# Unread TensorE products in the idle times at the norms of a two-block float32 network

### What does this kernel compute?

```python
def rms_norm(x, g):
    xf = x.astype(jnp.float32)
    y = xf * lax.rsqrt(jnp.mean(xf * xf, axis=-1, keepdims=True) + EPS)
    return (y * g.astype(jnp.float32)).astype(x.dtype)
...
    for i in range(DEPTH_2):
        last = i == DEPTH_2 - 1
        kind = i % N_MIXERS
        ...
        mod_l = (silu_c @ w_mod[i] + b_mod[i])[:, None, :]
        ...
        h_l = rms_norm(x_lat, g_norm_mix[i]) * (1.0 + sc1_l) + sh1_l
        ...
        x_lat = x_lat + gt1_l * y_l
        h_l = rms_norm(x_lat, g_norm_mlp[i]) * (1.0 + sc2_l) + sh2_l
        x_lat = x_lat + gt2_l * sq_relu_mlp(h_l, w_mlp_in[i], w_mlp_out[i])
```

```python
    u = jax.nn.silu(layer_norm(u, ln_g, ln_b))
    return u @ w_pw2 + b_pw2
```

### What was edited?

`keep_on(n, out)` makes n float32 products of a 128x128 matrix of ones with a constant of 128x512 into a bank of PSUM whose contents are not read. They wait for nothing and nothing waits for them. There are 45: three behind the first block's last norm but one; two, two and four around the convolution's norm; two at each of the last three heads of the last scan and four ahead of that scan's output; twelve ahead of the norm in front of layer 0; one between the modulation blocks of each of the six norms of layers 0 to 2; four and two behind the two norms of the last layer.

```diff
+    def keep_on(n, out):
+
+        for _ in range(n):
+            mm(out[:, :], ones, cst("restart"), start=True, stop=True)
...
     norm_sum(S)
+    keep_on(3, bank[7])
     for p, n in enumerate((8, 8, 6)):
         stage(n, b.xn1, S, fresh=(p == 0))
...
             beside = slow_unit(b.xn, t) if ahead else iter(())
+            if last_layer and h:
+                keep_on(2, bank[0])
             pe.wait_ge(*R.answered("kdt_ready", "kdt_taken"))
...
             mod_sums(MODU * LAYERS - 1, i, bank[7], 0)
+            keep_on(4, bank[0])
         for k in first_units(b.xn, (t, t), tail=2):
...
         depthwise(7)
+        keep_on(2, bank[2])
         join(7)
...
         mm(bank[5][:, :], ones, b.dw[:, KC - 1, :], start=False, stop=True).then_inc(*R.made("mean_ready"))
+        keep_on(2, bank[2])
         pe.wait_ge(*R.next("stat_read"))
...
                 .then_inc(*R.made("first_summed" if c < KC - 1 else "sum_ready"))
+        keep_on(4, bank[2])
         for _ in first_units(b.xn, (T2, T2)):
...
         if i == LAYERS - 1:
             norm_sum(t)
+            keep_on(2 if which else 4, bank[7])
             if which:
                 return
...
+        if i == 0 and which == 0:
+            keep_on(12, bank[7])
         norm_sum(t, within=block)
-        block(2)
+        block()
+        keep_on(1, bank[7])
+        block()
```

### What does the profiler show before the change?

The page is one execution under the profiler, slowest core; times in us unless marked ns, Lnnn a source line. Parts: engine busy times, 40 slices in busy tenths (PEclk is TensorE's granted clock), DMA queues, the critical chain, the costliest instruction groups (busy, mean ns, idle before and its releaser), DMA issues.

```text
span 3141.6 us, 45274 instructions
## 1 busy us (share of the span) xinstructions
PE 2967.5 (94%) x19566; PEld 2439.9 (78%) x19566; DVE 1563.9 (50%) x2164; ACT 1203.4 (38%) x1682; POOL 307.3 (10%) x288
## 2 busy tenths in 40 slices
PE   8999888997999999999989999999899999898999
PEld 7988878996864777887657788876578888774899
DVE  4467756554446433334775333345744333546554
ACT  3245574444334322323344222343432233424443
POOL 1000001102000111112001011100111111000110
PEclk9999999998999999999999999999999999998999
DMA  7836314453410354223204432241032222223353
GB/s 281 309 129 240 121 68 161 163 187 126 171 54 28 140 190 153 94 94 149 79 30 181 168 140 102 94 152 54 1 148 107 95 94 94 100 103 135 147 182 128
DMA packets 59607, 407.62 MB, mean 130 GB/s; under 512 B 6504, under 2 KB 9832, under 8 KB 11024
## 3 DMA queue, kind: packets, MB, share of 16 engines
q1 hardware_dynamic: 58368, 401.02, 34.9%
q0 software_dynamic: 1040, 3.71, 0.4%
HBM read 403.62 MB, written 1.09 MB: 129 GB/s over the span
## 4 chain that ended last, share of the span: by engine, by line
PE 87%; DVE 6%; ACT 5%; issue 2%; POOL 0%; DMA 0%; DVEq 0%; ACTq 0%; POOLq 0%
PE bank L542 25%; PE bank L543 24%; PE bank L544 24%; PE bank L639 2%; DVE wlo L1850 2%; ACT whi L1222 2%; PE bank L1034 1%; PE bank L980 1%; PE bank L648 1%; PE bank L974 1%; PE bank L984 1%; PE bank L1106 1%; ACT part L1488 1%; PE bank L1122 1%; PE bank L1140 0%
## 5 line engine op out<-in xcount | busy, mean ns | idle before, releaser
L1850 DVE TENSOR_TENSOR wlo<-raw,whi 128x2048 fp32r<-128x2048 f32 x282 | 647.5, 2296 | 420.4 <-ACT whi L1222 420.3
L1222 ACT CAST whi<-raw 128x2048 fp32r<-128x2048 f32 x282 | 536.6, 1903 | 678.4 <-PE bank L544 674.2
L542 PE MATMUL bank<-xnhi,whi 128*128 128x512 f32 (+1 forms) x1776 | 673.6, 379 | 37.1 <-DVE wlo L1850 14.3
L543 PE MATMUL bank<-xnlo,whi 128*128 128x512 f32 (+1 forms) x1776 | 657.5, 370 | 0.0
L544 PE MATMUL bank<-xnhi,wlo 128*128 128x512 f32 (+1 forms) x1776 | 656.2, 369 | 0.0
L542 PEld LDWEIGHTS bank<-xnhi,whi 128*128 128x128 f32 x1776 | 341.7, 192 | 137.9 <-issue 60.6
L544 PEld LDWEIGHTS bank<-xnhi,wlo 128*128 128x128 f32 x1776 | 342.2, 193 | 56.2
L543 PEld LDWEIGHTS bank<-xnlo,whi 128*128 128x128 f32 x1776 | 342.6, 193 | 51.2 <-issue 0.2
L542 PE MATMUL bank<-hidhi,whi 128*128 128x512 f32 (+1 forms) x1024 | 373.0, 364 | 0.0
L543 PE MATMUL bank<-hidlo,whi 128*128 128x512 f32 (+1 forms) x1024 | 371.4, 363 | 0.0
L544 PE MATMUL bank<-hidhi,wlo 128*128 128x512 f32 (+1 forms) x1024 | 371.2, 363 | 0.0
(11 more groups left out here) (321 smaller groups left out, 4171.2 us busy)
## 6 DMA issues: line engine op xcount, KB each, us to landing
raw<-in_wall SPq DMA_DIRECT2D x378, 1024.0 KB, 4.8
x<-in_x SPq DMA_DIRECT2D x2, 1024.0 KB, 7.7
bias<-relative_offsets POOLq DMA_DIRECT2D x2, 768.0 KB, 7.0
x<-relative_offsets POOLq DMA_DIRECT2D x2, 768.0 KB, 9.6
out<-x SPq DMA_DIRECT2D x1, 1024.0 KB, 4.8
vec<-in_vec SPq DMA_DIRECT2D x1, 665.0 KB, 9.7
cst<-in_cst SPq DMA_DIRECT2D x1, 465.0 KB, 10.7
rope<-in_rope POOLq DMA_DIRECT2D x1, 320.0 KB, 3.2
```

Source lines behind the costliest of these rows:

```text
L542: mm(out, wh, xh, start=first, stop=False)
L543: mm(out, wh, xl, start=False, stop=False)
L1222: nc.scalar.copy(b.whi[u % SPL][:], b.raw[pos % RAW][:]).then_inc(*R.made("hi_ready"))
L1850: ttn(b.wlo[u % SPL][:], b.raw[blocks[u] % RAW][:], b.whi[u % SPL][:], ALU.subtract).then_inc(*R.made("lo_ready"))
```

### What were the times without the change?

| | before |
|---|---|
| time, median of 3 runs | 3139.28 us (3137.59 to 3141.0) |
| profiled execution, own time / span | 3143.38 us / 3141.6 us |
| mean granted TensorE clock | 0.971 |
| TensorE products busy | 2967.5 us (94%) |
| TensorE weight loads busy | 2439.9 us (78%) |
| VectorE / ScalarE / GpSimd busy | 1563.9 / 1203.4 / 307.3 us |
| chain that ended last | PE 87%, DVE 6%, ACT 5%, issue 2% |

### What was expected?

The prediction took TensorE to bound the kernel (busy 94%, 87% of the chain of waits). Gains of 19 us less 3.4 made some 15, taken as 13: 3126 us, range 3116 to 3137.

### Faster or slower?

The edit hardly moved the run time (-0.36%).

The changed kernel takes 3130.72 us (median of 11 runs, 3125.4 to 3134.48) against 3140.43 us for the kernel before (11 runs): a ratio of 0.9964 with a 95% interval of 0.9955 to 0.9973, so 0.36% or about 11 us faster by that ratio. The profiled execution took 3125.87 us, with a span of 3124.1 us and a mean granted clock of 0.986 (before: 3143.38, 3141.6 and 0.971).

A forecast was written before the change was run, and what follows sets the result against it.

The forecast's parts named there:

- Cost of one product: Each added product takes 0.86 us at full clock; 45 make 39 us of TensorE work, most falling into idle time.
- Norm ahead of layer 0: Twelve products fit into 14.85 us of idle time; sums and block between fall from 5.71 to about 3 us: 2.5 us.
- The modulated norms' single products: One product in each gap at six norms; the four where the clock fell win back 7.4 us.
- Convolution's norm: At the convolution: wins about 1.5 us in the norm's sums and 2 us in the units behind its 5.04 us gap.
- The last two norms: At the two last norms: the added products win 3.5 us.
- First block's norm: At the first block's norm: paced by GpSimd, so a gain near 0.
- Scan heads: At three scan heads: about 2 us won, since VectorE and ScalarE pace them.
- Products ahead of the last scan's output: Four products where TensorE idled only 0.30 us: 3.4 us lost.
- The rival outcome: Clock already fallen when products begin: 1.7 us each, overrunning their gaps; kernel about 3152 us; slower given 0.07.
- the deduction for clocks that would not hold: Whole sum: some 15 us taken down to 13 us, as some clocks will not hold.

### Why was the prediction right, and where its sum was not?

The prediction said that the products keep TensorE's clock up through idle times that other engines set, that the work behind then runs at full speed, and that this wins some 13 us of 3139 us; it gave 3126 us and a range of 3116 to 3137 us. The kernel takes 3130.72 us, 0.9964 of before (0.9955 to 0.9973). The mechanism and the range held; one term of the sum failed outright and another in part, and that the total still came near is partly luck, as the sum at the end of the list shows.

**The main cause of the gain is the clock granted to TensorE at the end of its idle times.** At the norm ahead of layer 0, the norm's sums and the modulation's block between them took 5.71 us at a granted clock of 0.50 and 2.99 us once twelve products filled most of the 14.85 us ahead of them. Windows of the kernel before, then of the changed kernel, over the same twenty records of TensorE (us; busy of PE, PEld, DVE, ACT, POOL; clock; DMA, GB/s):

```profile
770.00:776.00 6.00, 5.43 (x20) 1.93 (x21) 0.42 (x1) 2.88 (x2) 0.93 (x2) 0.50 0.08 19
```

```profile
770.00:773.00 3.00, 2.91 (x20) 1.20 (x21) 0.42 (x1) 2.40 (x2) 0.45 (x1) 1.00 0.11 33
```

With four instead of twelve, TensorE idled 9.76 us after its last product, the clock was 0.50 again and the stretch took 5.57 us. So work early in the gap did not do; work up to near its end did. Whether a few products placed late would do as well as twelve was not run.

The Trainium skill, page "TensorE: Matmul & The Clock Gate", section "Part 1: The HAM clock gate (the "warmup" mystery)", calls the lower clock the default and says that activity releases it; this case's traces agree, with 0.50 behind the idle 9.76 us and 1.00 where products had filled the gap.

Step by step:

- **Cost of one product (forecast 0.86 us):** 0.89 us at full clock, so 45 of them are 40 us of work.
- **Norm ahead of layer 0 (forecast 2.5 us):** 2.8 us in each of three traces with the twelve products, and it pays by itself.
- **The modulated norms' single products (forecast 7.4 us):** 6.4 us between the two traces. The forecast took all of what the trace of before lost to the lower clock, and the step failed in two ways. One product did not always hold the clock: at layer 1's second norm the changed kernel still ran at 0.50 from 1677.0 to 1680.4 us, and gained 1.3 us instead of 2.2. And the loss itself is partly luck: with only the last layer's products in the kernel, these norms had none, and their stretches were still 4.7 us shorter than in the trace of before. Against that execution the single products win 1.7 us, against the one of before 6.4 us; four traces with these products lie 6.0 to 6.4 us below the trace of before. With only the modulated norms' products the kernel ran at 0.9976 of before (0.9966 to 0.9987), 7.5 us, of which the twelve ahead of layer 0 make 2.8 us; that leaves 4.7 us for the single ones, with an uncertainty of some 3 us.
- **Convolution's norm (forecast 3.5 us):** 3.6 us. Three traces with these products show 3.6 to 3.7 us; two without them lie 0.1 and 1.1 us above the trace of before. No kernel had these products alone, so their worth is read from traces and not from times.
- **The last two norms (forecast 3.5 us):** nothing, and this is the term that failed outright. At the first of them the clock held and no time came of it, because VectorE and ScalarE set the pace there. The chain of waits, short pauses of instruction issue aside, runs through these two alone from 2687.95 to 2707.31 us before and from 2673.26 to 2692.63 us after, 19.4 us in both, and at its end TensorE waits as long for the last tile (timelines of TensorE before, then after):

```profile
2707.31 0.50 PE L542 MATMUL bank<-xnhi,whi 128*128 128x512 f32 x1 [0.67 <-DVE xnlo L2241]
```

```profile
2692.63 0.50 PE L542 MATMUL bank<-xnhi,whi 128*128 128x512 f32 x1 [0.67 <-DVE xnlo L2258]
```

  Windows of the kernel before, then of the changed kernel, over nearly the same work:

```profile
2696.00:2700.00 4.00, 3.62 (x12) 2.62 (x12) 4.00 (x6) 3.67 (x8) 0.00 (x0) 0.50 0.27 82
```

```profile
2681.00:2685.00 4.00, 2.68 (x13) 1.88 (x14) 4.00 (x5) 3.67 (x7) 0.00 (x0) 1.00 0.22 43
```

  The clock went from 0.50 to 1.00, and TensorE's busy time in 4 us fell from 3.62 to 2.68 us: the time won went into waiting for tiles. At the last norm the clock fell in spite of two products (a window of the changed kernel):

```profile
2929.00:2937.00 8.00, 7.69 (x32) 6.34 (x31) 5.23 (x11) 6.75 (x13) 0.00 (x0) 0.57 0.00 0
```

  There ScalarE starts a tile every 0.94 us (2929.03, 2929.97, 2930.91 us), and TensorE at half clock keeps that pace (2929.64, 2930.58, 2931.52 us), so up to the last tile a faster clock would have had little to win.
- **First block's norm (forecast 0, paced by GpSimd):** 0.0 us, though the clock held there.
- **Scan heads (forecast 2 us):** 1.7 us between the two traces. Each head's two products cost 1.72 us where they stand; the stretch up to the next head's gives back 1.71, 2.04 and 3.15 us. Without any product there, an execution still gained 0.9 us at the last head, so their own share lies between 0.8 and 1.7 us.
- **Products ahead of the last scan's output (forecast 3.4 us lost):** 3.43 us lost, since TensorE had idled only 0.30 us there. Without them, the stretch up to the next pair of units took 15.61 us instead of 19.04 us, and the kernel 0.9952 of before (0.994 to 0.9963); that interval overlaps with the changed kernel's, so it is the traces that show this loss.
- **The rival outcome** (the clock low when products begin, so that they overrun their gaps) did not come: the twelve took 12.16 us, a little over the 10.7 us of twelve at full clock, and left 2.85 us of idle time.
- **Not forecast:** 4.8 us of the difference between the traces lie in stretches with no product, 3.1 us of them at the first head of the last scan. They come and go with the execution; at that head three traces gained 3.1 us, one 1.6 us, and one lost 1.3 us. Why the three with the products of both the norms and the last layer agree there was not settled.

The places of the products and the units behind the scan's output add up to 12.7 us between the two traces (17.5 less 4.8). The forecast's terms made some 15.5 us, taken down to 13 us for clocks that would not hold; what fell short were the last two norms (3.5 us), the single products (1 us) and the heads (0.3 us), and 1.5 us behind the scan's output and 0.4 us at two other places came on top. So 12.7 meets 13 partly by luck: the deduction for clocks that would not hold stood in for two norms that had nothing to win, and gains that were not forecast filled up the rest. The measured 0.36%, or 11 us, is less than the 17.5 us between the traces because the trace of before is 2.9 us slower than its median and that of after 4.9 us faster than its own; in which stretches the other executions differ from these two is not known.

### What carries over to other kernels?

Work that nobody reads pays in an idle time of TensorE if it lasts to near the end of the gap and if TensorE paces what comes behind. The sign to look for is a clock of 0.50 behind the gap with the chain of waits running through TensorE there; how full the other engines are did not tell here. At layer 2's first norm VectorE was busy all of 2 us and ScalarE 1.97 us at either clock, and yet the stretch came down from 13.41 to 11.31 us, for from 2070.96 us on the chain of before runs through TensorE's products. At the last layer's first norm VectorE was as full, the chain ran through VectorE and ScalarE, and the faster clock turned into waiting. Where there is no gap, the products cost their full time, 0.89 us each here. Before summing losses from one trace, compare the same stretch in a second execution, as a low clock comes and goes there.

### What did the runs show of the hardware?

The clock can fall behind short waits as it does behind a long idle time, and not in each execution: at layer 2's first norm the same gap of 1.47 us, with one of 0.76 us behind it, was followed by a clock of 0.50 in the profiled execution of the kernel before (13.41 us to the next sums) and by 1.00 in that of the kernel with the last layer's products alone (11.31 us), whose TensorE products are the same up to there. The Trainium skill, page "TensorE: Matmul & The Clock Gate", section "Part 1: The HAM clock gate (the "warmup" mystery)", says that the moment of the change depends on a phase that a kernel's start does not reset, so that the number of slow products differs between runs of one kernel; these two executions agree with it. The changed kernel's eleven times, 3125.4 to 3134.48 us, fit it too: the four fastest were granted a mean clock of 0.985 to 0.986, the seven others 0.983 to 0.985.

A higher mean clock is not a shorter time by itself: with the last layer's products alone the median of the granted clock rose from 0.971 to 0.974, and the time stayed at 1.0005 of before (0.9995 to 1.0015).
